# Differential attention units between the products of a value projection

### What is the reference?

```python
def shared_kv(x, kv_norm_g, kv_w):
    kv = rmsnorm(x, kv_norm_g) @ kv_w
    k = partial_rope(kv[..., :DIFF_Q_W] ...)
    v = kv[..., DIFF_Q_W:]
...
    def block_fn(i):                      # one block of 128 queries
        s = jnp.einsum('bqhcd,bkhcd->bhcqk', qb, k) * scale
        p = masked_softmax(s, mask[None, None, None])
        a = p[:, :, 0] - lam * p[:, :, 1]
        return jnp.einsum('bhqk,bkhd->bqhd', a.astype(v.dtype), v)
...
    o = rmsnorm(o, subln_g) * (1.0 - lam_init)
    return o.reshape(B, S, DIFF_V_W) @ w_out
```

### Which lines change?

Between the products of the last value group, after the k-tile named, TensorE now runs scores 2, turn 0, turn 1, scores 3, value product 0, and turn 2 with value product 1. Unit 3 takes the same score banks as unit 2, and `pair_of` gives the pairs of the later ones. VectorE and ScalarE split the last value chunk in halves around maxima and exponentials of units 0 and 1. In the loop that remains (units 4 to 7) VectorE's order is: copy aT u, copy heads u-1, maxima u+2, mixing u+1; it was: copy heads u-2, copy aT u, maxima u+3, mixing u+2.

```diff
+def pair_of(u):
+    return 0 if u == 2 else (u + 1) % 2
...
# TensorE
-                        if kk == 1 and early is not None:
-                            early()
+                        if kk in after:
+                            after[kk]()
...
-                banks = psU[:, u, :, :] if u < 2 else psA[:, 2 * (u % 2):2 * (u % 2) + 2, :]
+                banks = psU[:, u, :, :] if u < 2 else psA[:, 2 * pair_of(u):2 * pair_of(u) + 2, :]
...
-                if u >= 4:
-                    pe_.wait_ge(sem["dnegmax"], u - 1)
-                    pe_.wait_ge(sem["dprobs"], 4 * (u - 1))
+                elif u in (2, 4):
+                    pe_.wait_ge(sem["proj_act"], NG + 4 + u // 2)
+                    pe_.wait_ge(sem["proj_dve"], NG + 4 + u // 2)
+                else:
+                    last_user = 2 if u == 3 else u - 2
+                    pe_.wait_ge(sem["dnegmax"], last_user + 1)
+                    pe_.wait_ge(sem["dprobs"], 4 * (last_user + 1))
...
+            def second_unit():
+                diff_transpose(2)
+                diff_pv(1)
+            under_values = {1: lambda: diff_scores(2), 2: lambda: diff_transpose(0), 3: lambda: diff_transpose(1),
+                            4: lambda: diff_scores(3), 5: lambda: diff_pv(0), 6: second_unit}
...
-            diff_transpose(0)
-            diff_transpose(1)
-            diff_scores(3)
-            diff_pv(0)
-            for u in range(2, ND):
+            diff_transpose(3)
+            diff_pv(2)
+            diff_scores(4)
+            diff_scores(5)
+            for u in range(4, ND):
                 if u + 2 < ND:
                     diff_scores(u + 2)
                 diff_transpose(u)
                 diff_pv(u - 1)
...
# ScalarE
+                if c == 9:
+                    for u in range(2):
+                        split(C_KV + 11, (u,))
+                        exps(u, u, "d", free_diff, psU[:, u, :, :])
                 if c == 10:
-                    for u in range(2):
-                        exps(u, u, "d", free_diff, psU[:, u, :, :])
+                    exps(2, 0, "d", free_diff, diff_banks(2))
+                    split(C_DO)
+                    exps(3, 1, "d", free_diff, diff_banks(3))
...
-            for u in range(ND):
-                if u + 2 < ND:
-                    exps(u + 2, u % TT, "d", free_diff)
-                if u >= 2:
-                    head_squares(u - 2)
-                if u in (1, 3):
-                    split(C_DO + 1, (u // 2,))
+            head_squares(0)
+            head_squares(1)
+            for u in range(4, ND):
+                exps(u, u % TT, "d", free_diff, diff_banks(u))
+                if u != 5:
+                    head_squares(2 if u == 4 else u - 3)
+                if u in (5, 6):
+                    split(C_DO + 1, (u - 5,))
+            head_squares(5)
...
# VectorE
+                if c == 9:
                     for u in range(2):
                         maxima(u, u, "d", psU[:, u, :, :])
-                    for u in range(2):
-                        mix_probs(u)
-                    maxima(2, 0, "d")
+                        split(C_KV + 11, (u,))
+                if c == 10:
+                    mix_probs(0)
+                    maxima(2, 0, "d", diff_banks(2))
+                    mix_probs(1)
+                    copy_aT(0)
+                    copy_aT(1)
+                    mix_probs(2)
+                    split(C_DO, (0,))
+                    maxima(3, 1, "d", diff_banks(3))
+                    split(C_DO, (1,))
+                    mix_probs(3)
+                    copy_aT(2)
+                    out_heads(0)
+                    out_heads(1)
...
-            for u in range(ND):
-                nb = u % TT + 1
-                if u >= 2:
-                    out_heads(u - 2)
-                dve.wait_ge(sem["dT_bank"], u + 1)
-                if u >= 2:
-                    dve.wait_ge(sem["do_bank"], u - 1)
-                dve.tensor_copy(aT[:, u % 2, :, 0:nb, :], psT[:, u % 2, :].rearrange("p (e b q) -> p e b q", e=2, b=2)[:, :, 0:nb, :]).then_inc(sem["dT_ready"], 1)
-                if u + 3 < ND:
-                    maxima(u + 3, (u + 3) % TT, "d")
-                if u + 2 < ND:
-                    mix_probs(u + 2)
-            out_heads(ND - 2)
+            copy_aT(3)
+            maxima(4, 0, "d", diff_banks(4))
+            maxima(5, 1, "d", diff_banks(5))
+            out_heads(2)
+            mix_probs(4)
+            for u in range(4, ND):
+                copy_aT(u)
+                out_heads(u - 1)
+                if u + 2 < ND:
+                    maxima(u + 2, u % TT, "d", diff_banks(u + 2))
+                if u + 1 < ND:
+                    mix_probs(u + 1)
```

More of the change, by code:

```diff
@@ L443, in xT_part, with project @@
                         last.then_inc(sem["xT_bank"], 1)
-            def project(s0, h_hi, h_lo, out, width, k_tiles, h_waits=None, between=None, early=None):
+            def project(s0, h_hi, h_lo, out, width, k_tiles, h_waits=None, between=None, after={}):
                 for half in range(2):
@@ L730, in _ @@
                 project(2 * g, hA_hi, hA_lo, [psA[:, 2 * (g % 2) + t, 0:width] for t in range(TT)], width, 4,
-                        0 if g == 0 else None, (lambda: q_transposes(range(4, 8))) if g == 5 else None, x_rest if g == 0 else None)
+                        0 if g == 0 else None, (lambda: q_transposes(range(4, 8))) if g == 5 else None, {1: x_rest} if g == 0 else {})
                 if g == 1:
@@ L950, in diff_scores @@
                 nk = (t + 1) * P
-                banks = psU[:, u, :, :] if u < 2 else psA[:, 2 * (u % 2):2 * (u % 2) + 2, :]
-                if u == 0:
+                banks = psU[:, u, :, :] if u < 2 else psA[:, 2 * pair_of(u):2 * pair_of(u) + 2, :]
+                if u < 2:
                     pe_.wait_ge(sem["dq_act"], 2)
                     pe_.wait_ge(sem["dq_dve"], 2)
-                if 2 <= u < 4:
-                    pe_.wait_ge(sem["proj_act"], NG + 3 + u)
-                    pe_.wait_ge(sem["proj_dve"], NG + 3 + u)
-                if u >= 4:
-                    pe_.wait_ge(sem["dnegmax"], u - 1)
-                    pe_.wait_ge(sem["dprobs"], 4 * (u - 1))
+                elif u in (2, 4):
[5 more added lines that the diff above has]
+                    pe_.wait_ge(sem["dprobs"], 4 * (last_user + 1))
                 for e in range(2):
@@ L971, in diff_scores @@
                 last.then_inc(sem["dscores"], 1)
[L973 to L985, removed]
             def diff_transpose(u):
@@ L1008, in diff_pv @@
                 last.then_inc(sem["do_bank"], 1)
-            ND = DH // 2 * TT
-            diff_transpose(0)
-            diff_transpose(1)
-            diff_scores(3)
-            diff_pv(0)
-            for u in range(2, ND):
+            def second_unit():
[3 more added lines that the diff above has]
+                            4: lambda: diff_scores(3), 5: lambda: diff_pv(0), 6: second_unit}
+            for g in range(6):
+                if g >= 2 and g != 5:
+                    pe_.wait_ge(sem["proj_act"], NG + g - 1)
+                    pe_.wait_ge(sem["proj_dve"], NG + g - 1)
+                if g == 5:
+                    diff_scores(0)
+                    diff_scores(1)
+                    pe_.wait_ge(sem["proj_act"], NG + 4)
+                    pe_.wait_ge(sem["proj_dve"], NG + 4)
+                hh, hl = (hB_hi, hB_lo) if g in (2, 3) else (hA_hi, hA_lo)
+                project(C_KV + 2 * g, hh, hl, [psA[:, 2 * (g % 2) + t, :] for t in range(TT)], 512, 4,
+                        {0: 2 * KT, 2: 3 * KT}.get(g), {3: dk_transposes, 4: dq_transposes}.get(g), under_values if g == 5 else {})
+            ND = DH // 2 * TT
+            diff_transpose(3)
[3 more added lines that the diff above has]
+            for u in range(4, ND):
                 if u + 2 < ND:
@@ L1450, in _, with diff_banks @@
             ffn(0, C_F0, 1)
+            def diff_banks(u):
+                return psA[:, 2 * pair_of(u):2 * pair_of(u) + 2, :]
             h_hi(hA_hi, O_KG, 2, ks=range(4))
@@ L1489, in _ @@
                         act.activation(qrT[:, 2 * i:2 * i + 2, :].rearrange("p m q -> p (m q)"), free_banks[i], ACT.Copy, scale=SCALE).then_inc(sem["dq_act"], 1)
+                if c == 9:
+                    for u in range(2):
+                        split(C_KV + 11, (u,))
+                        exps(u, u, "d", free_diff, psU[:, u, :, :])
                 if c == 10:
-                    for u in range(2):
-                        exps(u, u, "d", free_diff, psU[:, u, :, :])
-                if 2 <= c < 11:
+                    exps(2, 0, "d", free_diff, diff_banks(2))
+                    split(C_DO)
+                    exps(3, 1, "d", free_diff, diff_banks(3))
+                if 2 <= c < 9:
                     split(C_KV + c + 2)
@@ L2063, in mix_probs, with out_heads, copy_aT, diff_banks @@
```

(14 more changed lines are left out.)

### Where does the old version spend its time?

How to read it: one execution, slowest core, us unless ns; L and a number is a source line. 1 busy time by engine, 2 the same in 40 slices (tenths; PEclk the granted TensorE clock), 3 DMA queues, 4 the chain that set the end, 5 groups by cost and what they waited for, 6 DMA issues and landing times.

```text
span 655.8 us, 10747 instructions
## 1 busy us (share of the span) xinstructions
PE 631.4 (96%) x3606; PEld 527.7 (80%) x3606; DVE 537.6 (82%) x971; ACT 417.3 (64%) x815; POOL 22.8 (3%) x70
## 2 busy tenths in 40 slices
PE   7999989999999999999999999979999999999995
PEld 6998756678878888888897888757988888888894
DVE  4588797975988888888889656798799888888897
ACT  7554575746856666666668455674866666666665
POOL 2100000000000000000002000051000000000000
PEclk9999998999999999999999999999999999999998
DMA  7768040034255554545535445504445555555531
GB/s 288 262 236 304 4 189 2 1 129 146 98 213 207 186 189 185 187 185 190 187 148 175 176 165 190 193 2 161 167 162 210 212 182 189 184 190 186 190 119 65
DMA packets 21441, 109.12 MB, mean 166 GB/s; under 512 B 2592, under 2 KB 2976, under 8 KB 12448
## 3 DMA queue, kind: packets, MB, share of 16 engines
q1 hardware_dynamic: 21120, 108.48, 45.4%
q10 hardware_dynamic: 288, 0.22, 0.1%
HBM read 107.64 MB, written 1.05 MB: 166 GB/s over the span
## 4 chain that ended last, share of the span: by engine, by line
PE 83%; DVE 9%; POOL 2%; ACT 2%; DMA 2%; issue 2%; SPq 0%; DVEq 0%; POOLq 0%
PE psU L597 19%; PE psA L429 14%; PE psA L430 13%; PE psA L431 13%; PE psU L602 10%; DVE arena L1958 1%; PE psU L817 1%; DVE stat L1932 1%; PE psU L802 1%; DMA stage<-in_w_ffn_in 1%; PE psA L779 1%; PE psU L440 1%; PE psU L577 1%; PE psU L576 1%; PE psU L575 1%
## 5 line engine op out<-in xcount | busy, mean ns | idle before, releaser
L597 PE MATMUL psU<-hA,win_hi 128*128 128x512 f32 x608 | 190.8, 395 | 0.0
L602 PEld LDWEIGHTS psU<-hA,win_lo 128*128 128x128 f32 x608 | 114.2, 188 | 26.6
L602 PE MATMUL psU<-hA,win_lo 128*128 128x256 f32 x608 | 119.4, 278 | 0.0
L1651 DVE TENSOR_TENSOR win_lo<-stage,win_hi 128x1024 fp32r<-128x1024 f32 x86 | 104.8, 1221 | 1.8 <-ACT win_hi L1169 1.8
L1169 ACT ACTIVATE win_hi<-stage 128x1024 fp32r<-128x1024 f32 x89 | 93.3, 1050 | 9.8 <-PE psA L431 5.6
L597 PEld LDWEIGHTS psU<-hA,win_hi 128*128 128x128 f32 x608 | 95.3, 189 | 2.8
L1677 DVE SCALAR_TENSOR_TENSOR arena<-arena,prm 128x255 f32<-128x255 f32 (+1 forms) x168 | 77.2, 480 | 3.7 <-ACT arena L1181 0.7
L1560 DVE TENSOR_TENSOR win_lo<-stage,win_hi 128x1024 fp32r<-128x1024 f32 (+3 forms) x54 | 60.8, 1163 | 16.4 <-ACT win_hi L1097 16.3
L429 PE MATMUL psA<-wout_hi,act_hi 128*128 128x512 f32 x168 | 66.0, 393 | 1.4 <-DVE act_lo L1716 1.1
L430 PE MATMUL psA<-wout_lo,act_hi 128*128 128x512 f32 x168 | 65.6, 390 | 0.0
L431 PE MATMUL psA<-wout_hi,act_lo 128*128 128x512 f32 x168 | 65.4, 389 | 0.0
(11 more groups left out here) (279 smaller groups left out, 1085.9 us busy)
## 6 DMA issues: line engine op xcount, KB each, us to landing
stage<-in_w_ffn_in SPq DMA_DIRECT2D x44, 1024.0 KB, 5.4
stage_out<-in_w_ffn_out SPq DMA_DIRECT2D x44, 516.0 KB, 3.5
stage<-in_w_kv SPq DMA_DIRECT2D x8, 1024.0 KB, 4.8
stage<-in_w_group SPq DMA_DIRECT2D x4, 1024.0 KB, 6.7
stage<-in_w_dq SPq DMA_DIRECT2D x4, 1024.0 KB, 4.9
stage<-in_w_dout SPq DMA_DIRECT2D x4, 1024.0 KB, 4.8
stage<-in_w_nsa_out SPq DMA_DIRECT2D x3, 1024.0 KB, 4.9
stage<-in_w_phi SPq DMA_DIRECT2D x2, 1024.0 KB, 5.8
```

The source lines that it names most:

```text
L597: mm(o, win_hi[:, slot, cs], hA[:, k, :, :].rearrange("p a q -> p (a q)"), start=k == 0, stop=False)
L602: last = mm(o[:, 0:S], win_lo[:, slot, cs], hA_hi[:, k2, :], start=False, stop=k2 == KT - 1)
L1651: last = dve.tensor_tensor(win_lo[:, slot, cs], stage[:, slot, cs], win_hi[:, slot, cs].bitcast(F32), sub)
```

### How long did it take before?

| what | us |
|---|---|
| median of three runs | 656.75 (653.66 to 657.1) |
| profiled execution: time, span | 657.56, 655.8 |
| busy over the span: TensorE, VectorE, ScalarE | 631.4, 537.6, 417.3 |
| first product of the last value group starts | 407.60 |
| last product of the last value group starts | 419.37 |
| first product of the output projection starts | 441.89 |
| scores of a 128-key unit: matmuls, mask | 0.71, 0.39 |
| scores of a 256-key unit: matmuls, mask | 1.14, 0.39 |
| turns of units 0 and 1 together | 0.82 |
| value product of a 128-key unit, of a 256-key unit | 0.61, 1.16 |
| wait of TensorE for GpSimd's scaled heads, at 445.34 | 0.45 |

### Faster or slower?

Run time stayed within half a per cent, up by 0.49%.

The changed kernel takes 659.83 us (median of 22 runs, 657.33 to 663.74) beside 656.63 us for the kernel before (22 runs): ratio 1.0049, 95% interval 1.0033 to 1.0066, so 3.2 us slower.

A forecast was written before the change was run, and what follows sets the result against it. TensorE was taken to bound the projection until 419.6 us, then VectorE the eight units. Turn 7 starting 3.3 us later, less about 0.45 returned in the output projection, gave +2.8 us: 659.5 us, range 655.0 to 662.5.

The forecast's parts named there:

- The moved work is not removed, so the projection ends about 5 us later: Last value projection on TensorE: inserted turns, scores and value products lengthen it by about 5 us, ending near 424.6.
- a switch of 0.1: TensorE in the last value projection: each switch to or from inserted work was estimated to cost 0.1 us.
- Turn 4 starts 0.9 us later: Between projection and turn 4: 3.5 us to 428.1, then 2.6 on VectorE, so turn 4 starts near 430.8, 0.9 later.
- Steps of 3.95, 3.7 and 3.3 us: Turns 4 to 7: 3.95 us at an even unit, 3.7 at an odd, 3.3 at the last; before, 2.85 a unit.
- the chain was the one forecast: Turn to turn: turn 0.45, value product 1.1, copy 0.35, maxima through mixing 1.85, handing over 0.2: 3.95 us at even units.
- After turn 7 all stays as it was, but for 0.45 us that return at the wait for GpSimd: Output projection: about 0.45 us comes back where TensorE waited for GpSimd's scaling of heads, which now starts earlier.
- The way to the other side: Units 4 to 7: early turn 4 and ready value products remove about 5 us TensorE idle: 651.6 us; over 0.5% faster, 0.12.

### Why was the prediction right?

The main cause of the 3.2 us is the order of VectorE's instructions in the loop over the last four units, not the work that was moved. VectorE takes its instructions in the order of the program: in the changed kernel the copy of heads 3 stood idle 0.54 us for value product 3 and started at 427.87, and only then came maxima 6 (428.21) and mixing 5. The change put the copy of heads u-1, which waits for value product u-1, ahead of the maxima and of mixing u+1, and mixing u+1 is what the very next turn waits for. From turn to turn the work ran in a chain, turn, value product, copy, maxima, mixing, and from turn 4 to turn 7 it took 11.52 us instead of 8.56. With this order alone, and nothing moved under the projection, the kernel took 659.21 us against 655.52 (ratio 1.0054); with everything moved and only the copy placed behind the mixing it took 656.39 (1.001) and the turns 8.80 us; with the copy left where it was but the mixing one unit further ahead, 654.77 (0.9989) and 8.56 us. It takes both, the copy's place and the missing lead.

Point by point:

- *The moved work is not removed, so the projection ends about 5 us later.* Right in kind, too large: from the group's first product to its last 419.97 - 404.46 = 15.51 us instead of 419.37 - 407.60 = 11.77, so 3.74. The cost of an insertion was mis-sized: a turn of a 128-key unit was put at 0.45 us plus a switch of 0.1, while in the trace the next product starts 0.13 us after turn 0 (409.66 to 409.79) and the product after it another 0.32 later instead of the usual 0.23, which makes 0.22 us. The largest insertion, scores 3, cost 1.40 us by the same reckoning, nearly the 1.45 it was put at. (The prediction speaks of two turns; three are moved, 0, 1 and 2, and its sum has all three.)
- *Turn 4 starts 0.9 us later.* Counted from the group's first product it started 0.34 us earlier, by the same term. The 6.2 us from the projection's end to turn 4 were forecast rightly (424.6 to 430.8; measured 420.20 to 426.43). So the projection grew by 3.74 us, while the stretch from its last product to turn 4 shrank by 4.08 (from 10.54 to 6.46): that is why the move brings so little even where the loop's order is mended, within the measurement of no change.
- *Steps of 3.95, 3.7 and 3.3 us.* Measured 3.77, 3.89 and 3.86. At the even units 4 and 6 the chain was the one forecast, with a wait of 0.54 us for the value product each time. At the odd unit 5 the copy of heads 4 waited for nothing: there the chain ran from the turn over the copy of the turned probabilities, and the copy of heads added only its own 0.33 us (431.50 to 431.83). The last step was 0.56 us longer than forecast; in it a small operation of mixing 7, which forms its factor, took 0.91 us instead of 0.22 (below). With the copy behind the mixing that operation took 0.22 us again, so 0.69 of the 2.72 us that the turns gained there (11.52 to 8.80) come from it.
- *After turn 7 all stays as it was, but for 0.45 us that return at the wait for GpSimd.* The 0.45 us returned (the stretch behind the first output product is 8.99 us instead of 9.44). Missed was the clock: after idle times of 2.79 and 2.53 us TensorE was granted 0.50 instead of 1.00, and turn 7 to the output projection took 4.43 us instead of 3.42. With the copy behind the mixing the clock fell as well and that stretch took 4.43 us, and with the mixing a unit further ahead it fell and the stretch took 3.80, so this loss does not hang on the order alone.
- *The way to the other side: turn 4 early, the copies find their value products done, and about 5 us of TensorE's idle time disappear.* Turn 4 was early, but by 0.34 us only, and the copies waited at two of the three steps.

The forecast was +2.8 us and the measurement +3.2. The mechanism was right, and that the number came so close is in part luck, because two misses run against each other: turn 4 was put 1.2 us too late, and 1.0 us of slow clock with 0.6 us of longer steps was not foreseen.

### What carries over to other kernels?

In an engine that runs in program order, an instruction that waits for work released only a moment ago must not stand ahead of the one on which the next step hangs: put the late consumer behind it, or keep the urgent one a unit ahead. To cost a reordering, walk the chain once from one turn to the next with the durations of the trace; here that gave the steps to within 0.6 us. Work moved into a stretch where the engine is already full lengthens that stretch (here by 3.74 us) about as much as it shortens the one behind (here by 4.08 us); what it gains is only the waits that it really takes out.

### What did the runs show of the hardware?

TensorE's clock fell after gaps of less than 3 us. In the changed kernel with only the copy of heads placed behind the mixing the idle times ahead of turns 6 and 7 were 2.46 and 1.03 us, TensorE's busy time from turn 5 to turn 6 was 1.11 of 3.56 us, and the clock was 0.62 on average from turn 7 to the output projection. With the mixing one unit further ahead they were 1.69 and 0.44 us, and the clock was 0.65 from turn 6 to turn 7 and 0.82 from there to the output projection. In the kernel before the longest of these idle times was 1.44 us and the clock stayed at 1.00. The runs do not separate what decides between these cases. The Trainium skill, page "TensorE: Matmul & The Clock Gate", section "What's actually happening", names the two levels, 1.2 and 2.4 GHz, and says that the gate follows how busy TensorE has been; the trace of the full change agrees, with the granted clock at 1.00 from turn 5 to turn 6 and 0.50 from turn 7 on.

VectorE seems to have waited for GpSimd inside an instruction, without a semaphore. In the changed kernel the factor of mixing 7 (a small operation with two inputs in SBUF, the on-chip memory) started at 436.07, took 0.91 us and ended at 436.98, where it takes 0.22 to 0.24 elsewhere; GpSimd's scaling of the heads had started at 435.92 and ended at 436.96:

```profile
435.92 1.04 POOL L320 TENSOR_TENSOR tokB<-tokB,stat 128x512 f32<-128x512 f32 x1
```

In the kernel before the same factor started at 436.87, took 0.63 us and ended at 437.50, and GpSimd's operation (436.44, 1.04 us) ended at 437.48. In the other three runs the factor of mixing 7 did not run beside this scaling, and it took 0.22 us in each. The Trainium skill, page "SBUF — State Buffer", section "Who interferes with whom", says that a VectorE instruction with two inputs in SBUF contends with a GpSimd instruction that reads SBUF, and that the order of issue decides which of the two is blocked; both traces agree, since GpSimd had started first and the factor ended 0.02 us after it. No run was made to separate it from another cause.
